# Opening of a two-layer backbone: early quads in the remainders' buffer, first weights sooner, 36 key products moved in, four unread products

### What does this kernel compute?

```python
def adaln(cond, w, b):
    m = jax.nn.silu(cond) @ w + b
    return jnp.split(m, 3, axis=-1)
...
    for i in range(DEPTH):
        shift, scale, gate = adaln(c, ada_w[i], ada_b[i])
        shift_c, scale_c, gate_c = adaln(c_ctx, ada_w[i], ada_b[i])
        h = rmsnorm(x, norm_w[i]) * (1.0 + scale[:, None]) + shift[:, None]
        hc = rmsnorm(ctx, norm_w[i]) * (1.0 + scale_c) + shift_c
        # layer 0: gated linear attention, 4 heads, q and k 256 wide, v and gate 512 wide, w_in (2048, 6144)
        # layer 1: differential softmax attention, 8 heads, w_in (2048, 8192)
        x = x + gate[:, None] * y          # y: the mixer's output times w_out (2048, 2048)
```

### What was edited?

- Quads 2, 6 and 3 go to the second half of the buffer of the activations' remainders (`acts_lo`), which is not written until group 3. The first weights (chunk 0, pair 0) are issued right behind the first four quads, and no weights wait for used quads.
- The sum of group 0 stands ahead of quad 4, and ACT splits pair 0 ahead of the group's high parts. Both halves of pair 0 stand ahead of the sum of group 1. On DVE the split of pair 1 comes behind group 1.
- 36 products (the first four of 16 row tiles of the first key tile of heads 1 to 3) run between quads 12 and 16; heads 1 to 3 leave them out and add the kept part. The gate's columns, which use the same bank, come later.
- Four products whose result is not read stand ahead of quads 3 and 4.
- At the end, the last pair finishes one token tile before the other, and the second tile is finished and stored in halves.

```diff
+def later_head(c):
+    return 0 < c < OUT0 and c % 3 == 0
+def width(c, p):
+    if later_head(c):
+        return 2 * P if p < EARLY_PAIRS else 3 * P
+    return 3 * P if c < 0 else CW
...
-        quad_slot = [ada_w[:, 0], ada_w[:, 1], raw_quads[:, 4:8]] + [u_quads[:, t] for t in range(NT)]
-        quad_slot.append(raw_quads[:, 0:4])
+        lo_quads = nc.alloc_sbuf_tensor_at("lo_quads", [P, 8, CW], F32, offset=lo_at + 4 * 8 * TOK)
+        quad_slot = [ada_w[:, 0], ada_w[:, 1], lo_quads[:, 0:4]] + [u_quads[:, t] for t in range(NT)]
+        quad_slot.append(lo_quads[:, 4:8])
...
-            BEHIND = {5: (0, 0), 7: (0, 1), 9: (OPEN, 0), 10: (OPEN, 1), 13: (0, 2), 14: (0, 3),
+            BEHIND = {3: [(0, 0)], 7: [(0, 1)], 8: [(OPEN, 0), (OPEN, 1)], 10: [(EARLY, 0)], 11: [(EARLY, 1)],
+                      15: [(0, 2)], 16: [(0, 3)], 17: [(OPEN, 2)], 18: [(OPEN, 3)], 20: [(0, 4)], 22: [(0, 5)],
...
             for n in range(QUADS):
                 startup_quad(n)
-                    if p == 0:
-                        sp.wait_ge(ada_used, 4 if c == 0 else 7)
...
ACT
             group_rows(0)
+            split(0, 0)
             first_highs(0)
-            split(0, 0)
...
TensorE, projection of a head
+                        first = 2 * EARLY_PAIRS if later_head(c) and t == 2 else 0
+                        if k < first:
+                            continue
...
TensorE, opening
+            def unread(n):
+                for _ in range(n):
+                    pe.matmul(bank[0][:], ident[:], d1m[:].rearrange("p t i -> p (t i)"), start=True, stop=True)
...
             row_transposes(12)
-            startup_quads(2, 4)
+            inverse_rms_row()
+            startup_quads(2, 3)
             lambda_sums()
-            inverse_rms_row()
+            pe.wait_ge(*moved(12))
+            unread(2)
+            startup_quads(3, 4)
+            gate_weight_transposes()
+            startup_sum(0)
+            unread(2)
             startup_quads(4, 5)
-            startup_sum(0)
-            gate_weight_transposes()
+            first_pair(0, range(1))
             startup_quads(5, 6)
-            first_pair(0, range(1))
+            first_pair(0, range(1, 2))
             startup_quads(6, 8)
             startup_sum(1)
-            first_pair(0, range(1, 2))
             startup_quads(8, 9)
-            first_pair(1, range(1))
+            first_pair(1)
             startup_quads(9, 10)
-            first_pair(1, range(1, 2))
             later_keys(0, 0)
-            startup_quads(10, 12)
+            startup_quads(10, 11)
             later_keys(0, 1)
-            gate_columns(range(0, 2))
-            startup_quads(12, 14)
+            startup_quads(11, 12)
             later_keys(0, 2)
+            startup_quads(12, 13)
+            early_keys(0)
+            startup_quads(13, 14)
+            early_keys(1)
             startup_quads(14, 16)
-            gate_columns(range(2, 4))
             startup_sum(2)
+            early_keys(2)
...
-            gate_columns(range(4, 6))
+            gate_columns(range(0, 4))
...
-            gate_columns(range(6, 8))
+            gate_columns(range(4, 8))
...
DVE, first_group
+                if g == 0:
+                    low(0, 0)
                 first_remainder(last)
...
DVE, opening
             first_group(0)
-            low(0, 0)
             rows_scaled(range(4, 8))
-            low(0, 1)
-            first_group(1)
-            rows_scaled(range(8, 12))
-            low(OPEN, 0)
-            rows_scaled(range(12, NK))
             dve.wait_ge(a1_hi_ok, 1)
...
-            low(OPEN, 1)
+            rows_scaled(range(8, 10))
+            first_group(1)
+            low(0, 1)
+            rows_scaled(range(10, NK))
+            lows(OPEN, range(2))
...
TensorE, last pair
+                for t in range(2):
+                    for e in range(2):
+                        for i, (a, w) in enumerate(((hi[:, k, x], wl), (hi[:, k, x], wh), (lo[:, k, x], wh))):
+                            last = pe.matmul(out_, a, w, start=False, stop=(e == 1 and i == 2))
+                    last.then_inc(acc_ok if t == 0 else last_half, 1)
```

More of the change, by code:

```diff
@@ L127, with pieces @@
 ACT_TILES = (9, 11, 13, 15)
-OPEN = -1
+OPEN, EARLY = -1, -2
 OPEN_TILES = G_HEADS - 1
+EARLY_PAIRS = 2
+ORDER = [(c, 2 * g + i) for g in range(PAIRS // 2) for c in ((0, OPEN, EARLY) if g == 0 else (0, OPEN)) for i in range(2)]
+ORDER += [(c, p) for c in range(1, CHUNKS) for p in range(PAIRS)]
+SEQ = {cp: n for n, cp in enumerate(ORDER)}
 def seq(c, p):
[L136 to L148, removed]
+    return SEQ[c, p] if c <= 0 else SEQ[c, 0] + p
+def later_head(c):
[4 more added lines that the diff above has]
+    return 3 * P if c < 0 else CW
+def pieces(c, p):
+    if later_head(c):
+        return 1 if p < EARLY_PAIRS else 2
+    if c < 0:
         return OPEN_TILES
-    return 2 if c < OUT0 and c % 3 == 0 or DIFF <= c < OUT1 else 1
+    return 2 if c == 0 or DIFF <= c < OUT1 else 1
 def landed(c, p):
[L156 to L159, removed]
+    return 16 * sum(pieces(*ORDER[n]) for n in range(seq(c, p) % RING, seq(c, p) + 1, RING))
 def open_bank(g, i):
@@ L229, in build @@
         hi = sb("acts_hi", [P, NK, TOK], F32R)
+        lo_at = -(-nc.sbuf_base // 32) * 32
         lo = sb("acts_lo", [P, NK, TOK], F32R)
@@ L276, in build @@
         a1_raw = work[0:2 * NK, NT * D:NT * D + P * G_RANK].rearrange("e (p r) -> e p r", r=G_RANK)
-        raw_quads = raw[:].rearrange("p r j n -> p (r j) n")
         u_quads = u[:].rearrange("p t (j n) -> p t j n", n=CW)
-        quad_slot = [ada_w[:, 0], ada_w[:, 1], raw_quads[:, 4:8]] + [u_quads[:, t] for t in range(NT)]
-        quad_slot.append(raw_quads[:, 0:4])
+        lo_quads = nc.alloc_sbuf_tensor_at("lo_quads", [P, 8, CW], F32, offset=lo_at + 4 * 8 * TOK)
+        quad_slot = [ada_w[:, 0], ada_w[:, 1], lo_quads[:, 0:4]] + [u_quads[:, t] for t in range(NT)]
+        quad_slot.append(lo_quads[:, 4:8])
         vec1 = view(10240, P)
@@ L310, in build @@
         keys_kept = u[:, 0:OPEN_TILES, 2 * CW:3 * CW]
+        early_part = view(0, OPEN_TILES, TOK)
+        early_kept = (u[:, 0, CW:2 * CW], u[:, 3, 2 * CW:3 * CW], u[:, 1, CW:2 * CW])
+        early_last = u[:, 0, 2 * CW:3 * CW]
         x1T = view(0, NK, TOK)
@@ L382, in build @@
         open_t, open_out = sem("open_t"), sem("open_out")
+        early_t, early_out, early_copied = sem("early_t"), sem("early_out"), sem("early_copied")
         freed = [sem(f"freed{i}") for i in range(NT)]
@@ L439, in build @@
         y_out = [sem(f"y_out{i}") for i in range(2)]
+        last_half = sem("last_half")
         dve_step = sem("dve_step")
@@ L550, in q_and_k, with parts, early_keys @@
             def q_and_k(h):
-                return side_by_side(wg, h * G_DK, h * G_DK + key0, P if h > 0 else 2 * P)
+                both = side_by_side(wg, h * G_DK, h * G_DK + key0, P if h > 0 else 2 * P)
+                def parts(p, slot):
+                    return both(p, slot)[1:] if h > 0 and p < EARLY_PAIRS else both(p, slot)
+                return parts
+            def early_keys(p, slot):
+                return [(slot[:, :, i * P:(i + 1) * P],
+                         wg[:, 2 * p:2 * p + 2, bass.ds((i + 1) * G_DK + key0, P)]) for i in range(OPEN_TILES)]
             def later_keys(p, slot):
@@ L584, in attention_head @@
                 load_chunk(c + 1, q_and_g, following)
-            BEHIND = {5: (0, 0), 7: (0, 1), 9: (OPEN, 0), 10: (OPEN, 1), 13: (0, 2), 14: (0, 3),
-                      17: (OPEN, 2), 18: (OPEN, 3), 20: (0, 4), 22: (0, 5), 23: (OPEN, 4), 24: (OPEN, 5),
-                      26: (0, 6), 28: (0, 7), 29: (OPEN, 6), 30: (OPEN, 7)}
+            BEHIND = {3: [(0, 0)], 7: [(0, 1)], 8: [(OPEN, 0), (OPEN, 1)], 10: [(EARLY, 0)], 11: [(EARLY, 1)],
+                      15: [(0, 2)], 16: [(0, 3)], 17: [(OPEN, 2)], 18: [(OPEN, 3)], 20: [(0, 4)], 22: [(0, 5)],
+                      23: [(OPEN, 4)], 24: [(OPEN, 5)], 26: [(0, 6)], 28: [(0, 7)], 29: [(OPEN, 6)], 30: [(OPEN, 7)]}
             for n in range(QUADS):
                 startup_quad(n)
-                if n in BEHIND:
-                    c, p = BEHIND[n]
-                    if p == 0:
-                        sp.wait_ge(ada_used, 4 if c == 0 else 7)
-                    load_pair(c, p, later_keys if c == OPEN else q_and_k(0))
+                for c, p in BEHIND.get(n, ()):
+                    load_pair(c, p, {0: q_and_k(0), OPEN: later_keys, EARLY: early_keys}[c])
             gla_head(0, q_and_k(1))
@@ L618, in _ @@
             load_chunk(CHUNKS - 1, out1(3), None)
+            sp.wait_ge(y_ok, 3 * 2 + 2)
+            sp.dma_start(out[0][P:2 * P, 3 * CW:7 * CW // 2], yrow[:, 3, 0:CW // 2]).then_inc(y_out[1], 16)
         @block.gpsimd
@@ L637, in split @@
             def split(c, p):
-                s, w = seq(c, p) % RING, width(c)
+                s, w = seq(c, p) % RING, width(c, p)
                 act.wait_ge(raw_in[s], landed(c, p))
@@ L727, in _ @@
```

(102 more changed lines are left out.)

### Where does the old version spend its time?

The page is one execution under the profiler, slowest core; times in us unless marked ns, Lnnn a source line. Parts: engine busy times, 40 slices in busy tenths (PEclk is TensorE's granted clock), DMA queues, the critical chain, the costliest instruction groups (busy, mean ns, idle before and its releaser), DMA issues.

```text
span 1575.9 us, 19506 instructions
## 1 busy us (share of the span) xinstructions
PE 1545.3 (98%) x7602; PEld 1251.7 (79%) x7602; DVE 1161.7 (74%) x1799; ACT 607.5 (39%) x934; POOL 2.2 (0%) x9
## 2 busy tenths in 40 slices
PE   5999999999999999999999999999999999999998
PEld 3567888788888878888878788888888888888886
DVE  4544878887787789677887787768676868676865
ACT  4222444433444434542232454333343424343642
POOL 0000000000000000000000000000000000000000
PEclk9999999999999999999999999999999999999999
DMA  9996444544544364345776354545445454252554
GB/s 332 363 371 205 131 138 124 186 157 121 168 135 154 113 216 160 108 127 154 251 256 214 95 166 149 177 154 175 143 138 159 136 172 147 94 174 81 162 177 143
DMA packets 177352, 269.02 MB, mean 171 GB/s; under 512 B 12534, under 2 KB 111024, under 8 KB 176588
## 3 DMA queue, kind: packets, MB, share of 16 engines
q1 hardware_dynamic: 170464, 256.55, 51.5%
q10 hardware_dynamic: 6796, 11.22, 2.1%
HBM read 265.60 MB, written 2.12 MB: 170 GB/s over the span
## 4 chain that ended last, share of the span: by engine, by line
PE 87%; DVE 6%; DMA 4%; issue 1%; ACT 1%; SPq 0%; ACTq 0%; DVEq 0%
PE bank L1175 68%; PE bank L1637 5%; DMA ada_w<-in_ada_w 3%; DVE ada_w L1690 3%; PE bank L1351 2%; PE bank L1107 2%; PE bank L1260 1%; PE bank L1261 1%; PE bank L1262 1%; DVE w_lo L1665 1%; DMA u<-in_ctx 1%; PE bank L1407 1%; PE bank L1408 1%; PE bank L1409 1%; PE bank L1589 1%
## 5 line engine op out<-in xcount | busy, mean ns | idle before, releaser
L1175 PE MATMUL bank<-w_lo,acts_hi 128*128 128x512 f32 x1536 | 605.6, 394 | 2.3 <-DVE work L2059 0.8
L1175 PE MATMUL bank<-w_hi,acts_lo 128*128 128x512 f32 x1536 | 598.4, 390 | 0.0
L1175 PE MATMUL bank<-w_hi,acts_hi 128*128 128x512 f32 x1536 | 598.2, 389 | 0.0
L642 ACT ACTIVATE w_hi<-w_raw 128x1024 fp32r<-128x1024 f32 (+1 forms) x296 | 304.7, 1034 | 619.3 <-PE bank L1175 535.5
L1665 DVE TENSOR_TENSOR w_lo<-w_raw,w_hi 128x1024 fp32r<-128x1024 f32 (+1 forms) x296 | 349.8, 1191 | 171.3 <-ACT w_hi L642 170.9
L1175 PEld LDWEIGHTS bank<-w_lo,acts_hi 128*128 128x128 f32 x1536 | 288.4, 188 | 72.7 <-issue 10.2
L1175 PEld LDWEIGHTS bank<-w_hi,acts_lo 128*128 128x128 f32 x1536 | 288.3, 188 | 60.6
L1175 PEld LDWEIGHTS bank<-w_hi,acts_hi 128*128 128x128 f32 x1536 | 288.6, 188 | 57.2
L1690 DVE SCALAR_TENSOR_TENSOR ada_w<-ada_w,silu_p 128x1024 f32<-128x1024 f32 x210 | 261.4, 1280 | 41.0 <-DMA ada_w<-in_ada_w 38.0
L1175 PE MATMUL bank<-acts_hi,w_lo 128*128 128x512 f32 x208 | 83.5, 402 | 2.9 <-DVE acts_lo L1790 1.7
L1175 PE MATMUL bank<-acts_lo,w_hi 128*128 128x512 f32 x208 | 81.6, 392 | 0.0
(11 more groups left out here) (227 smaller groups left out, 1511.1 us busy)
## 6 DMA issues: line engine op xcount, KB each, us to landing
ada_w<-in_ada_w SPq DMA_DIRECT2D x144, 512.0 KB, 4.4
w_raw<-in_diff_w_in SPq DMA_DIRECT2D x256, 256.0 KB, 3.1
w_raw<-in_gla_w_in SPq DMA_DIRECT2D x64, 512.0 KB, 4.3
u<-in_ada_w SPq DMA_DIRECT2D x32, 512.0 KB, 9.6
w_raw<-in_gla_w_out SPq DMA_DIRECT2D x32, 512.0 KB, 4.5
w_raw<-in_diff_w_out SPq DMA_DIRECT2D x32, 512.0 KB, 4.8
w_raw<-in_gla_w_in SPq DMA_DIRECT2D x40, 256.0 KB, 4.0
w_raw<-in_gla_w_in SPq DMA_DIRECT2D x48, 128.0 KB, 3.5
```

The lines of the kernel that those rows point to most:

```text
L642: act.activation(w_hi[:, s, :, 0:w], raw[:, s, :, 0:w], ACT.Copy).then_inc(w_hi_ok, 1)
L1175: last = pe.matmul(bank[b][:], a, w, start=(k == 0 and i == 0), stop=(k == NK - 1 and i == 2))
```

### How fast was the old version?

| | us |
|---|---|
| median of 3 runs | 1578.0 (1576.43 to 1580.7) |
| the profiled execution's own time | 1577.87 |
| its span, first to last instruction | 1575.9 |
| PE busy | 1545.3 (98%) |
| DVE busy | 1161.7 (74%) |
| ACT busy | 607.5 (39%) |
| PE busy in 80 to 1560 us | all but 4 us |

### What was expected?

It took TensorE, busy all the time from about 80 us, as the bound; 1578.0 less 2.8 (opening) less 0.9 (end) gave 1574.3 us, between 1569.0 and 1577.5 in 8 of 10 cases.

### What happened to the run time?

New time over old: 1.0047, so close to no change.

The changed kernel takes 1586.15 us (median of 6 runs, 1584.81 to 1588.11), the kernel before 1578.51 us (6 runs): a ratio of 1.0047, with a 95% interval of 1.0037 to 1.0057. It is 7.6 us slower.

What follows compares the result with a forecast made beforehand.

Steps and rivals of the forecast that it cites:

- The step that failed: From about 80 us TensorE is always busy, so moving 36 products from heads to opening gains nothing, about 9 us each way.
- the way to the slower side: Wait before pair 1 drops the clock, unread products delay, heads return under 9 us: 1583 us; over 0.3% slower 0.06.
- The second term that failed: Opening, before about 80 us: less idle and slowed TensorE time, together a gain of about 2.8 us.
- Group 0: Opening: its sum no longer follows quad 4, so the first product starts at 37 to 38 instead of 40.27, full clock.
- Group 1: Opening: nothing covers its chain, TensorE waits 3 to 4 us, pair 1 starts at 50.5 to 52, hardly before 51.57.
- The fall of the clock: Opening, wait before pair 1: named only on the slower side, a slowed stretch costing 2 to 3 us.
- Group 2: Opening, 60 to 80 us: early keys cover its chain and return the 1.7 us idle there.
- The end: Kernel's end: finishing one tile six products sooner and storing the other in halves gives about 0.9 us.

### Why was the prediction wrong?

The forecast was 1574.3 us, 3.7 us below the 1578.0 us it started from; the kernel took 1586.15 us, 7.6 us more than the 1578.51 us before.

**The main cause.** 36 key products (12 of each of heads 1 to 3) were moved into the opening, to fill TensorE's waits there, and the heads could not use the time that this left them. With the products alone put back, the kernel took 1579.74 us instead of 1586.15: 6.4 us, of 7.6 lost in all. They are 8.2 us of TensorE's work. In the heads, from the gate logits of head 0 to the last product, taking them out saved 1.1 us (1405.2 against 1406.3). The opening was 7.1 us longer with them (the gate logits start at 173.88 us with them, at 166.81 without). 2.3 of these 7.1 us lie ahead of the first moved product, where the clock of the two executions differed; the other 4.8 are the products, less the waits and slowed products that they cover. How much of the 6.4 us between the medians is such a difference in the clock is not shown, and with another part of the change put back first the products are worth 1.2 us (see the costs that do not add up).

**Why the heads gave almost nothing back.** In the background of the heads, DVE weighs tiles of the modulation matrix (multiplies them by the condition and adds them up), and TensorE closes each half of this with a short product, the half sum. In the query and key chunk of heads 1 to 3 the half sum has to wait for a chain that starts where TensorE sets a weight buffer free and goes through split, weighing, loads of the next tiles, and the gating of the last head's output on DVE. In head 1 it takes 25.0 us before and 24.6 after the change. TensorE had 24.46 us of products beside it and now has 21.75, and its wait at the half sum went from 0.5 to 2.9 us (6.3 us at all half sums, before 0.8). This was shown by cutting the weighing and its loads to 64 of 1024 columns, in two kernels: from the gate logits to the last product the kernel with the products moved then took 1396.4 us and the one with them in the heads 1404.5, so 8.1 us came back, and the kernel with them moved was 1.9 us faster (1575.31 against 1577.20) where it had been 6.4 slower. Whether DVE or the loads of its tiles set the pace was not separated.

**The step that failed.** The prediction said that TensorE is busy all the time from about 80 us on, so that products moved from the heads into the opening gain nothing by themselves, some 9 us out and some 9 us in. That TensorE was busy was right, to 4 us in 1480. What does not follow is that its work is the only bound: in head 1 another chain was as long to within 0.5 us, and that can't be seen from a busy share. The row that warned was there before the change: TensorE's half sum of head 1 already waited 0.5 us for DVE. The heads returning less than 9 us was named as one part of the way to the slower side; it was taken to be unlikely, and the splits were blamed, where the weighing and its loads were what held them.

**The second term that failed.** The opening was to give 2.8 us. With the 36 products put back it still ended 5.0 us later than before (166.81 against 161.84), and 1.7 of the 2.8 us were to come from the products. Shown in its place are a wait of 3.4 us ahead of the second pair of weights, pair 1, with 24 products in 7.32 us behind it, and a wait of 1.6 us for group 2's sum, with 24 products in 7.30 us behind it that before took 5.72. That this kernel nevertheless came within 1.2 us of the one before is owed to 1.7 us at the end and to 1.8 us behind the opening whose cause is open.

**Group 0.** That the first product would start at 37 to 38 us and at full clock, after a sum that no longer follows quad 4, held for the clock (12 products in 2.96 instead of 4.48 us). The start was 39.38, because the second two of the four products whose result nobody reads took 3.52 us at the lower clock, against 1.82 for the first two. That was so in this execution. In one execution each of five other kernels, with the same program of TensorE up to that point, the first product started at 37.53, 37.79, 38.44 and 38.85 us where all four ran at full clock, and at 39.62 where the second two were slowed again. Whether the forecast of 37 to 38 was met is thus luck of the execution. Without all four the first product started at 35.84 and the opening ended 2.9 us sooner, but the kernel took 1585.29 us, hardly less: in head 1 the half sum then waited 3.0 us, the clock fell, and all but 0.4 us of the lead was gone.

**Group 1.** A wait of 3 to 4 us before pair 1 was expected and 3.4 came; pair 1 was to start at 50.5 to 52 and started at 53.70. The fall of the clock was only named as a risk, and it came: the 24 products of pair 1 took 8.05 us, where 24 at full clock take 5.67. With the order there put back alone the kernel took 1581.53 us, 4.6 less.

**Group 2.** The return of 1.7 us was forecast, as early keys would cover that group's chain. They did cover it, but from the end of pair 1 and quad 9 to the start of pair 2 only 0.3 us came of it: the time went from 20.1 to 26.2 us, with 8.2 us of key products more and 1.8 us of the gate's products fewer. 0.7 us of a new wait for the group's row went against it; the rest was not taken apart.

**The end.** 0.9 us were forecast and 1.7 were gained: from the end of the last product to the end of the span it is 4.2 us instead of 5.9.

**The costs do not add up.** With both the products and the order of group 1 put back the kernel took 1580.30 us, no less than with the products alone; with the order back first, the products are worth 1.2 us and not 6.4. So neither 6.4 nor 4.6 us is a share of the loss by itself. What holds in both comparisons is that the heads give back little (1.1 and 2.1 of 8.2 us). Without the moved products group 2's sum waits for ACT, and ACT for weights that the change loads behind quads 15 and 16, no longer 13 and 14; the next 24 products take 7.15 to 7.30 us at the lower clock. Most of that wait was hidden while the moved products stood in front of it. What the rest of the change is worth, with these loads put back as well, was not tried.

### What carries over to other kernels?

Before work is moved off a busy engine into another engine's or its own idle stretch, look at both ends: at the end that gives, find the next chain (here DVE and its loads, from a freed buffer to the next wait) and how much longer the busy engine's work is than that chain; only the difference comes back. A wait of 0.5 us on the "bound" engine can be the mark of such a chain, and cutting the suspected chain's work in both variants, as was done here, tests it in two runs. Where work is put ahead of a chain of small steps (sum, scale, split), keep enough products behind the sum to cover the chain, since the wait is paid a second time in clock.

### What did the runs show of the hardware?

In the changed kernel's opening the granted clock was lower behind a wait of 3.4 us on TensorE (0.83 in 40 to 60 us). At the half sum of head 1 a wait of about 3 us was not followed by a lower clock each time. After 2.90 us the eight products there took 1.07 us in the changed kernel, and after 2.79 us the same with the order of group 1 put back; in the kernel without the unread products, after 3.01 us:

```profile
292.04 1.94 PE L1163 MATMUL bank<-ada_w,sel_sb 128*32 128x512 f32 x8 [3.01 <-DVE ada_w L1773]
293.91 0.80 PE L1209 MATMUL bank<-acts_hi,w_lo 128*128 128x512 f32 x1
294.50 0.63 PE L1209 MATMUL bank<-acts_hi,w_hi 128*128 128x512 f32 x1
294.92 0.63 PE L1209 MATMUL bank<-acts_lo,w_hi 128*128 128x512 f32 x1
...
298.21 0.39 PE L1209 MATMUL bank<-acts_hi,w_hi 128*128 128x512 f32 x1
298.44 0.40 PE L1209 MATMUL bank<-acts_lo,w_hi 128*128 128x512 f32 x1
```

From the second product on they start 0.43 us apart, later 0.23; the mean granted clock was 0.62 in 290 to 295 us and 0.69 in 295 to 300. In that execution the lead of 2.9 us that it had at the gate logits of head 0 (170.99 against 173.88 us) was 0.4 us at those of head 1 (314.22 against 314.58). The two spacings are the two levels of the clock, 1.2 and 2.4 GHz. The Trainium skill, "TensorE: Matmul & The Clock Gate", Part 1, states that the lower level is the default and that activity releases it. The rows here agree: 0.43 us first, 0.23 later in the same stretch of products. What decided between the two outcomes at the half sum no run here shows.

The unread products, plain float32 with 512 columns, took 1.82 us for two at full clock (granted 1.00 in 28 to 32 us), 0.91 each, against 0.23 for one of the rounded products of the same size. As work put in to keep the clock up they are long enough to stand in the way: without them the opening ended 2.9 us sooner.
